# Three modulation parts of the first layer: from weight streaming on TensorE to sums on VectorE

## What was changed

Parts 2, 3 and 4 of the first layer no longer pass through the ring and TensorE's 64 matmuls. GpSimd issues 24 loads of 512 KB (one eighth of a part each) into two buffers that alternate; VectorE multiplies each by a column of the condition and adds it to one of two sums, one per condition; TensorE then adds the 128 partitions of the two sums with eight matmuls per part. VectorE does three tiles ahead of the first normalisation, five after each of the first three pairs and six after the fourth. The reductions stand after the third pair, after the fourth pair, and behind the first half of the value projection. A buffer is loaded again when the tile two before is summed.

```diff
+        EARLY = [2, 3, 4]
+        def early_tile(n):
+            return big[:, 12 + 2 * (n % 2):14 + 2 * (n % 2), :].rearrange("p a t -> p (a t)")
+        def early_sum(i):
+            return [big[:, a:a + 2, :].rearrange("p a t -> p (a t)") for a in (16 + 4 * (i % 2), 18 + 4 * (i % 2))]
...
+            def reduce_early(i):
+                pe.wait_ge(G("sel_set"), 1)
+                pe.wait_ge(G("early_summed"), 16 * (i + 1))
+                bk, fl = claim(("mr", 0, EARLY[i]), 7)
+                for x, acc in enumerate(early_sum(i)):
+                    for g in range(4):
+                        mm(bk[32 * g:32 * g + 32, 0:256], sel[:, 32 - x:64 - x], acc[:, 256 * g:256 * g + 256],
+                           x == 0, x == 1, fl if x == 1 and g == 3 else None)
...
                 qk_stat(2 * c2)
                 qk_stat(2 * c2 + 1)
-                if c2:
-                    turn_rows(0, 1 + c2)
-                if c2 < 3:
-                    modulation(0, 2 + c2)
+                if c2 == 2:
+                    reduce_early(0)
+            turn_rows(0, 2)
+            reduce_early(1)
             project_rows("v0", win, 2560, 0, range(4), (0,))
+            turn_rows(0, 3)
+            reduce_early(2)
             qk_rot(6)
             qk_rot(7)
+            turn_rows(0, 4)
...
-                    if c < 7:
-                        take_rows(0, 2 + c // 2)
+                    if c >= 5:
+                        take_rows(0, c // 2)
...
             for tt in range(4):
                 take_v(0, tt)
+            take_rows(0, 4)
...
+            def add_early(ns):
+                for n in ns:
+                    i, t = n // 8, n % 8
+                    if n == 16:
+                        full(dve, ("mr", 0, EARLY[0]))
+                    dve.wait_ge(G(f"early_in{n % 2}"), 16 * (n // 2 + 1))
+                    for x, acc in enumerate(early_sum(i)):
+                        if t:
+                            dve.wait_ge(G("early_summed"), 2 * n + x - 1)
+                            ins = STT(acc, early_tile(n), cs[:, t, x:x + 1], acc, MUL, ADD)
+                        else:
+                            ins = TS(acc, early_tile(n), cs[:, t, x:x + 1], None, MUL)
+                        ins.then_inc(G("early_summed"), 1)
+            add_early(range(0, 3))
             for c2 in range(5):
                 if c2 < 4:
                     qk_norm(2 * c2)
                     qk_norm(2 * c2 + 1)
+                else:
+                    modulation(0, 2)
+                    modulation(0, 3)
                 if c2:
                     for c in (2 * c2 - 2, 2 * c2 - 1):
                         turn_pairs(big[:, c, 0:S], tmp[:, 4 + c % 2, 0:S], ("rot", c)).then_inc(G("qk_rope"), 1)
-                    if c2 < 4:
-                        modulation(0, 1 + c2)
+                if c2 < 4:
+                    add_early(range(3 + 5 * c2, min(8 + 5 * c2, 24)) if c2 < 3 else range(18, 24))
+            modulation(0, 4)
...
                 norm_affine(n)
+                if n == 0:
+                    for k in range(24):
+                        if k >= 2:
+                            pool.wait_ge(G("early_summed"), 2 * k - 2)
+                        part = EARLY[k // 8]
+                        w = mod_w[0].rearrange("(p t) n -> p t n", t=8)
+                        pool.dma_start(early_tile(k), w[:, k % 8, D * part:D * part + D]).then_inc(G(f"early_in{k % 2}"), 16)
```

## The program it belongs to

```python
mod_l = (silu_c @ mod_w[i] + mod_b[i])[:, None, :]
mod_c = silu_cc @ mod_w[i] + mod_b[i]
sh1, sc1, g1, sh2, sc2, g2 = jnp.split(mod_l, 6, axis=-1)
h_lat = modulate(rms_norm(x, norm1_g[i]), sh1, sc1)
y_ctx, y_lat = conv_diff_mixer(h_ctx, h_lat, ...)       # q, k: normalised per head, rotated; then attention
x = x + g1 * y_lat
x = x + g2 * conv_ffn(modulate(rms_norm(x, norm2_g[i]), sh2, sc2), ...)
```

## Where the time went without the edit

| what | value |
|---|---|
| median of three runs | 2299.24 us (2297.59 to 2300.26) |
| the profiled execution's own time | 2297.96 us |
| its span in the trace | 2296.1 us |
| TensorE matmul busy | 2208.1 us (96%) |
| VectorE busy | 791.6 us (34%) |
| ScalarE busy | 372.3 us (16%) |
| GpSimd busy | 361.0 us (16%) |
| DMA | 602.77 MB, mean 263 GB/s |

### One profiled run, no edit

The page is one execution under the profiler, slowest core; times in us unless marked ns, Lnnn a source line. Parts: engine busy times, 40 slices in busy tenths (PEclk is TensorE's granted clock), DMA queues, the critical chain, the costliest instruction groups (busy, mean ns, idle before and its releaser), DMA issues.

```text
span 2296.1 us, 34118 instructions
## 1 busy us (share of the span) xinstructions
PE 2208.1 (96%) x11074; PEld 1267.0 (55%) x11075; DVE 791.6 (34%) x1723; ACT 372.3 (16%) x850; POOL 361.0 (16%) x2322
## 2 busy tenths in 40 slices
PE   7999999999999999999999999999999899999987
PEld 3464458888544688998888633333333233333323
DVE  1133655555571435874115322111112112111112
ACT  3222222111000322220224210000000000000001
POOL 0000010000001000000000033333333334333332
PEclk9999999999999999999999999999999999999999
DMA  9721342222584706558851499899899989989997
GB/s 380 259 72 56 103 137 91 92 92 72 183 263 160 237 2 202 166 163 293 267 194 56 178 411 422 356 422 422 361 422 422 422 360 422 422 355 422 422 422 300
DMA packets 196207, 602.77 MB, mean 263 GB/s; under 512 B 11042, under 2 KB 128034, under 8 KB 146850
## 3 DMA queue, kind: packets, MB, share of 16 engines
q1 hardware_dynamic: 193296, 598.64, 68.1%
q10 hardware_dynamic: 2834, 3.06, 0.4%
HBM read 600.62 MB, written 1.05 MB: 262 GB/s over the span
## 4 chain that ended last, share of the span: by engine, by line
PE 82%; DMA 10%; SPq 4%; DVE 2%; ACT 1%; issue 1%; POOL 0%; ACTq 0%; DVEq 0%; POOLq 0%
PE bank L372 52%; PE bank L929 28%; DMA wring<-in_w_gu 9%; SPq L2309 3%; DMA wring<-in_mod_w 1%; ACT big L1158 1%; DVE wring L1584 1%; PE bank L1018 1%; ACT tmp L1158 0%; DVE hT L1584 0%; PE bank L1011 0%; PE bank L680 0%; DVE big L1584 0%; PE bank L474 0%; DVE big L1590 0%
## 5 line engine op out<-in xcount | busy, mean ns | idle before, releaser
L929 PE MATMUL bank<-wring,big 128*64 128x512 f32 x3456 | 772.7, 596 | 42.0 <-DMA wring<-in_w_gu 32.9
L929 PEld LDWEIGHTS bank<-wring,big 128*64 128x64 f32 x3456 | 235.2, 137 | 529.0 <-issue 411.3
L372 PE MATMUL bank<-hT,wring 128*128 128x256 f32 (+2 forms) x1888 | 448.9, 391 | 4.4 <-POOL hT L2272 2.2
L372 PEld LDWEIGHTS bank<-hT,wring 128*128 128x128 f32 x1888 | 318.9, 190 | 117.1 <-issue 85.3
L372 PE MATMUL bank<-big,wring 128*128 128x256 f32 (+1 forms) x1096 | 342.0, 473 | 0.0
L2295 POOL COPY big<-hT 128x8 f32 x2240 | 313.9, 202 | 108.0 <-issue 107.9
L372 PEld LDWEIGHTS bank<-big,wring 128*128 128x128 f32 x1096 | 207.8, 190 | 130.5 <-issue 114.0
L372 PE MATMUL bank<-wring 128*128 128x256 f32 (+1 forms) x1408 | 246.2, 328 | 3.1 <-DVE wring L1584 3.0
L372 PEld LDWEIGHTS bank<-wring 128*128 128x128 f32 x1408 | 215.8, 191 | 23.1 <-DVE wring L1584 4.5
L1158 ACT ACTIVATE big<-bank 128x256 f32<-128x256 f32 (+3 forms) x240 | 90.0, 391 | 759.2 <-PE bank L1011 384.7
L1587 DVE TENSOR_SCALAR big<-bank 128x512 f32<-128x512 f32 (+1 forms) x74 | 50.2, 679 | 445.8 <-PE bank L929 444.2
(11 more groups left out here) (169 smaller groups left out, 1233.1 us busy)
## 6 DMA issues: line engine op xcount, KB each, us to landing
wring<-in_w_gu SPq DMA_DIRECT2D x256, 1024.0 KB, 18.7
wring<-in_w_down SPq DMA_DIRECT2D x128, 1024.0 KB, 18.6
wring<-in_ffn_w_up SPq DMA_DIRECT2D x44, 1024.0 KB, 5.1
wring<-in_mod_w SPq DMA_DIRECT2D x24, 1024.0 KB, 15.3
wring<-in_mod_w SPq DMA_DIRECT2D x48, 512.0 KB, 4.4
wring<-in_ffn_w_down SPq DMA_DIRECT2D x16, 1024.0 KB, 5.2
wring<-in_w_ada SPq DMA_DIRECT2D x16, 1024.0 KB, 5.3
wring<-in_w_in SPq DMA_DIRECT2D x14, 1024.0 KB, 11.9
```

The lines of the kernel that those rows point to most:

```text
L372: ins = pe.matmul(o, l, r, start=start, stop=stop, skip_group_check=True)
L929: ins = pe.matmul(o, l, r, start=start, stop=stop, skip_group_check=True)
```

## Timing with the edit

New time over old: 1.0061, so slower.

The kernel with the change takes 2312.39 us (median; 2312.22 to 2315.53), against 2299.75 us for the kernel before, a ratio of 1.0061 with a 95% interval of 1.0048 to 1.0074: 0.6% slower, which is 14 us by the ratio and 12.6 us by the medians (four executions of each kernel, so the median before differs a little from the one above).

A forecast was written before the change was run, and what follows sets the result against it. TensorE was taken to set the time: 9.6 us saved, but the last sum, ready near 132 us, stalls it some 16 us, so the rotation starts 6 to 7 us later. Expected 2305 us, 8 times in 10 between 2294 and 2314.

The forecast's parts named there:

- the 6 us that I had summed up: At the rotation of the last two key tiles: it starts 6 to 7 us later than before; slower had chance 0.58.
- TensorE sets the time here, so a delay passes to everything behind it: From 51 us on TensorE runs without a gap; delaying the last key tiles' rotation, at 125.83 us, delays everything behind.
- TensorE saves 9.6 us: On TensorE before that rotation: three groups of 64 matmuls go, 11.0 us; three of eight come, 0.5 us each.
- A wait of 1.8 us per pair of tiles, since a load takes 4.4 us and a tile 2.6 us: In VectorE's sums with two buffers: of twelve pairs about four hide the wait, so eight waits cost 14 us.
- The first loads compete with the weight stream, another 2 us: At the start of VectorE's sums: sharing with the weight stream adds 2 us to the waits for loads.
- The last sum was forecast near 132 us: On VectorE: first tile near 41 us, end near 120 us without waits, then load waits of 14 and 2 us.
- A stall of some 16 us ahead of the third reduction: On TensorE: the last sum comes late, so the saved 9.6 us become a stall of some 16 us.
- Loads that land faster or overlap better would turn it: GpSimd's loads land in under 2.6 us or overlap better: sums end near 118 us, kernel 2291 us; faster, chance 0.18.

## Looking back

### Why the prediction had the direction right and the size short

The forecast was 2305 us in a range of 2294 to 2314 us; 2312.39 us was measured. The way and the mechanism were right, but the loss of 12.6 us (by the medians) was more than twice the 6 us that I had summed up.

**The main cause.** With two buffers, the load of a tile starts only when the tile two before it is summed, and it needs longer than VectorE needs for the one tile in between. So VectorE waited for loads, its last sum came at 137.4 us, and TensorE, whose program has the third reduction ahead of the rotation of the last keys, stood still: 5.05 us ahead of the second reduction and 11.48 us ahead of the third. With six buffers instead of two (in room taken from the weight ring, 10 slots instead of 12) and nothing else changed in the loads and sums, the last sum came at 120.5 us, TensorE waited 4.28 us for them, and the kernel took 2298.35 us (ratio to the kernel before 0.9993) instead of 2312.39 us (1.0061). This is the cause of the slowdown that the runs show.

**"TensorE sets the time here, so a delay passes to everything behind it": right.** At the statistics behind the attention, the kernel with the change was 15.0 us behind the kernel before (273.43 against 258.41 us); the whole kernel lost 14 us. Four variants agree to about 2 us. With the weight ring cut to four slots the mark moved by +7.6 us against the kernel before and the whole kernel by +8 us (ratio 1.0034 of 2299 us); with six buffers by -2.8 and -2 us (0.9993); with six buffers and three tiles moved to earlier places in VectorE's program by -8.3 and -6 us (0.9973); with that order and two buffers by +17.6 and +18 us (1.0080).

**"TensorE saves 9.6 us": mis-sized, it is 7.8 us.** The three groups of 64 matmul instructions, 11.0 us, did go. But the trace counts two instructions for each float32 matmul call, so a reduction of eight calls is 16 instructions and takes 1.07 us, not 0.5 us: 3.2 us came back. That is 11.0 - 3.2 = 7.8 us. The variant with six buffers and the earlier tiles, in which TensorE did not wait for a sum, reached the rotation of the last keys at 117.42 us instead of 125.83 us, 8.4 us earlier; 0.3 us of it lie ahead of the first projection, and about as much is the turning of one part's rows (0.38 us), which the change does behind the rotation.

**"A wait of 1.8 us per pair of tiles, since a load takes 4.4 us and a tile 2.6 us": right, where the DMA engines were not full.** From 105 us on the waits were 1.62 to 1.80 us, but for one of 3.71 us behind a tile that VectorE only multiplies, in 1.42 us. In the run with the weight stream held back to four slots a load from GpSimd landed in a median of 3.9 us, against 2.4 us for a tile in VectorE. The Trainium skill (DMA: Bandwidth & Descriptors, section "Anatomy of one DMA — SWDGE (gpsimd) path") gives 2.0 us plus the bytes over 436 GB/s for one such transfer, an estimate of 3.2 us for 512 KB; the shortest landing in that run was 3.6 us, with loads of the weight stream beside it. No run here shows such a load alone, so the measured landing is what counts.

**"The first loads compete with the weight stream, another 2 us": the term that was most mis-sized.** Up to 75 us SyncE's queue kept the DMA engines full (windows from 40 to 80 us show a share above 1 and 349 to 362 GB/s), and VectorE's long waits for loads were 4.2 to 4.8 us instead of 1.8 us. Between the first tile and the last sum VectorE waited 26.3 us for loads, where I had 16 us. With the stream held back to four slots it waited 18.4 us, the last sum came 7.5 us earlier (129.9 against 137.4 us) and the kernel took 2306.7 us. So the weight stream cost some 8 us and not 2 us, and the two buffers by themselves 18 us and not 14 us. The Trainium skill (DMA: Bandwidth & Descriptors, section "SWDGE vs HWDGE vs iDMA") says that the loads issued by GpSimd and by the other engines feed different queues inside each DMA engine, which goes round between them. The trace agrees in so far as GpSimd's loads made headway behind a full queue of SyncE, at a landing of up to 8.4 us. This is the step that failed: I took the load's 4.4 us from a stage with room on the DMA engines (250 to 750 us of the kernel before, where SyncE's queue filled 32% and then 50% of their time) and added a token for a stage without.

The last sum was forecast near 132 us and came at 137.4 us. The waits were 10.3 us more than forecast and the first tile came 2.5 us later (43.5 us, not 41 us); VectorE's own instructions took 7 us less (67.6 us, not 74.7 us), which hid part of the error and was luck.

**"A stall of some 16 us ahead of the third reduction": right in sum, 16.5 us, by two errors that met.** It came in two waits, one of them ahead of the second reduction. The sums were 5.4 us later than forecast, which by itself would have made the stall about 21 us. But TensorE also ran slower on the way: without waits it comes to this place at 116.1 us (in the variant with six buffers and the earlier tiles), and here it was busy some 5 us longer before it stood still at 126.3 us. So the 16.5 us are luck.

**The clock was missing from the sum.** Behind the two waits TensorE ran at a granted clock of 0.50 (1.2 GHz) before it rose again to 1.00 (2.4 GHz): the value projection took 16.18 us instead of 14.08 us (the same projection with six buffers), two reductions 1.94 us instead of 1.07 us. The first projection, 15.67 us instead of 13.97 us, also ran partly at the lower clock (granted 0.74 and 0.84 from 34 to 42 us). So it did when the 24 loads were left out, and in none of the four other variants. In just these two traces TensorE had waited 0.3 us for a weight load at 31 us, before GpSimd issued anything; whether that is the cause is not shown, and the 1.7 us cannot be put down to the change. The rotation of the last keys started 14.4 us later than before (140.22 against 125.83 us), and the account closes: -7.8 us of work, +16.5 us of waits, and 5.7 us left for the slower running, of which the instructions named here show 1.7 + 2.1 + 2 x 0.87 = 5.5 us.

**"Loads that land faster or overlap better would turn it": the other side was named rightly, but it needs one thing more.** I had 2291 us for it. Six buffers, which do not make loads faster but take them out of VectorE's way, gave 2298.35 us by themselves, since six of the tiles stand behind the last normalisations in VectorE's program: with the 24 loads left out the same 4.28 us of waiting remained. Six buffers with only three tiles there (24 tiles dealt out 3, 6, 6, 6, 3 instead of 3, 5, 5, 5, 6) gave 2292.02 us (ratio 0.9973, 0.9964 to 0.9983), faster than the kernel before. The same deal with two buffers gave 2315.07 us. So the loads are the main cause, and the better order pays only when they are out of the way.

### What to carry to other kernels

Moving work from a full engine to an idle one gains only if the result is ready when the full engine's program asks for it: count the receiver's pace by the slower of its operations and the round of load, landing and release, with the number of buffers in it. Take the landing time from a stage whose DMA engines are as busy as in the stage at hand; here the busy weight stream made 7.5 us of the 17 us by which the last sum was later than with six buffers. And count a wait of TensorE at more than its length, since the work behind it may begin at the lower clock.

### What the runs showed of the hardware that I had not expected

- A 512 KB load from GpSimd's queue costs GpSimd 0.53 us to issue and lands in a median of 3.9 us with the weight stream held back; with SyncE's queue full, VectorE had the tiles that it waited for 6.4 to 8.2 us after the issue.
- On VectorE a float32 multiply-and-add of 128x1024 values takes 1.28 us, but the plain multiply that begins each sum only 0.75 us (1.42 us for two): the three first tiles of the parts cost 1.4 us instead of 2.5 us each.
- After 5.05 us of idle time TensorE's granted clock was 0.50 in the next 4 us stretch and 0.70 in the one after.
